# Stick-breaking attention of the last layer taken two heads at a time

## The diff under test

Scores of heads 2p and 2p+1 are issued alternately on the two halves of the array's rows, each into a bank of its own, with three pairs of banks in turn. ScalarE takes Abs, Exp and Ln of both heads in one instruction each (768 columns). VectorE writes `z - sp` back over the scores in PSUM, and `z_after` accumulates its sums on that bank, in two products where there were three; the separate addition and the `ls` tiles go, and ScalarE's second Exp reads the bank. `z_value` alternates the two heads on the two halves of the array's columns, into one bank. Scores of pair 0 move into the middle of unit 10, those of pair 1 ahead of unit 11, and the sums of pair 0 into the middle of unit 11. The modulation columns on VectorE move ahead of the last splits. The part of the first output unit that belongs to a pair follows three pairs later, and the second output unit's split is made in four quarters, one a pair, among the last pairs.

```diff
--- before.py
+++ after.py
-                 [(f"{n}{i}", (384,)) for n in ("az", "ez", "lz", "sp", "lk", "ls", "wz") for i in (0, 1)] +
-                 [("spare", (2048,)), ("tri", (128,)), ("blk", (128,)), ("sbmask", (2, 384))], second)
+                 [(n, (2, 384)) for n in ("az", "ez", "lz")] +
+                 [(f"{n}{i}", (384,)) for n, m in (("sp", 2), ("lk", 4), ("wz", 4)) for i in range(m)] + [("spare", (1280,)), ("tri", (128,)), ("blk", (128,)), ("sbmask", (2, 384))], second)
...
+        def z_bank(h):
+            return bank[2 + 2 * (h // 2 % 3) + h % 2]
...
+            def split_quarter(g, q):
+                if q == 0:
+                    act.wait_ge(landed[g % RING], 16 * (g // RING + 1))
+                    act.wait_ge(unit_done, g - 1)
+                at = slice(512 * q, 512 * q + 512)
+                ins = a.activation(r32(S[f"whi{g % 2}"][:, at]), slot(g, at.start, at.stop), ACT.Copy)
+                ins.then_inc(w_hi if q == 3 else w_half, 1)
...
-            def z_first(h):
-                act.wait_ge(z_ps, h + 1)
-                b = h % 2
-                seq.mark(a.activation(S[f"az{b}"], bank[2 + b][:, 0:384], ACT.Abs))
+            def z_first(pr):
+                act.wait_ge(z_ps, pr + 1)
+                at = 512 * (2 + 2 * (pr % 3))
+                z = psum[:, at:at + 1024].rearrange("p (c q) -> p c q", c=2)[:, :, 0:384]
+                seq.mark(a.activation(S["az"], z, ACT.Abs))
                 seq.wait()
-                seq.mark(a.activation(S[f"ez{b}"], S[f"az{b}"], ACT.Exp, scale=-1.0))
+                seq.mark(a.activation(flat(S["ez"]), flat(S["az"]), ACT.Exp, scale=-1.0))
                 seq.wait()
-                if h >= 2:
-                    act.wait_ge(z_sp, h - 1)
-                a.activation(S[f"lz{b}"], S[f"ez{b}"], ACT.Ln, bias=col("one")).then_inc(z_ln, 1)
+                if pr:
+                    act.wait_ge(z_sp, 2 * pr)
+                a.activation(flat(S["lz"]), flat(S["ez"]), ACT.Ln, bias=col("one")).then_inc(z_ln, 1)
 
             def z_second(h):
-                act.wait_ge(z_arg, h + 1)
-                if h >= 2:
-                    act.wait_ge(z_o, h - 1)
-                a.activation(S[f"wz{h % 2}"], S[f"ls{h % 2}"], ACT.Exp).then_inc(z_w, 1)
+                act.wait_ge(z_af, h + 1)
+                if h >= 4:
+                    act.wait_ge(z_o, h // 2 - 1)
+                a.activation(S[f"wz{h % 4}"], z_bank(h)[:, 0:384], ACT.Exp).then_inc(z_w, 1)
 
             def z_copy(pr):
-                act.wait_ge(z_o, 2 * pr + 2)
-                a.activation(r32(S["oTh"][:, pr, :]), bank[6 + pr % 2][:, 0:256], ACT.Copy).then_inc(z_out, 1)
+                act.wait_ge(z_o, pr + 1)
+                a.activation(r32(S["oTh"][:, pr, :]), bank[1][:, 0:256], ACT.Copy).then_inc(z_out, 1)
+            z_first(0)
             value_out(2)
-            z_first(0)
+            split(UNIT0["l1out"])
             z_first(1)
-            split(UNIT0["l1out"])
+            z_second(0)
+            z_second(1)
             value_out(3)
-            for h in range(1, SBH + 3):
-                if 2 <= h < SBH:
-                    z_first(h)
-                if 0 <= h - 1 < SBH:
-                    z_second(h - 1)
-                if h == 3:
-                    split(UNIT0["l1out"] + 1)
-                if h >= 3 and h % 2 == 1 and (h - 3) // 2 < 8:
-                    z_copy((h - 3) // 2)
+            for pr in range(2, SBH // 2):
+                z_first(pr)
+                z_second(2 * pr - 2)
+                z_second(2 * pr - 1)
+                z_copy(pr - 2)
+                if pr >= 4:
+                    split_quarter(UNIT0["l1out"] + 1, pr - 4)
+            z_second(SBH - 2)
+            z_second(SBH - 1)
+            z_copy(6)
+            z_copy(7)
...
+            dve.wait_ge(mcol_ps, 32)
+            modulation(MCOL_AT[2], 66, 96)
+            v.tensor_copy(small[:, 46:47], col("one")).then_inc(mcol_ready, 1)
             split(G0 + 10)
             head_scale(0, 4)
             split(G0 + 11)
             head_scale(4, 8)
-            dve.wait_ge(mcol_ps, 32)
-            modulation(MCOL_AT[2], 66, 96)
-            v.tensor_copy(small[:, 46:47], col("one")).then_inc(mcol_ready, 1)
             dve.wait_ge(late_in, 64)
 
-            def z_first(h):
+            def z_keep(h):
 
                 b = h % 2
-                z = bank[2 + b][:, 0:384]
-                dve.wait_ge(z_ln, h + 1)
-                v.scalar_tensor_tensor(S[f"sp{b}"], z, 0.0, S[f"lz{b}"], ALU.max, ALU.add).then_inc(z_sp, 1)
+                dve.wait_ge(z_ln, h // 2 + 1)
+                v.scalar_tensor_tensor(S[f"sp{b}"], z_bank(h)[:, 0:384], 0.0, S["lz"][:, b, :], ALU.max, ALU.add
+                                       ).then_inc(z_sp, 1)
                 dve.wait_ge(z_sp, h + 1)
-                if h >= 2:
-                    dve.wait_ge(z_af, h - 1)
-                    dve.wait_ge(z_w, h - 1)
-                v.tensor_tensor(S[f"lk{b}"], S[f"sp{b}"], S["sbmask"][:, 0, :], ALU.mult).then_inc(z_lk, 1)
-                v.scalar_tensor_tensor(S[f"ls{b}"], z, 1.0, S[f"sp{b}"], ALU.mult, ALU.subtract).then_inc(z_ls, 1)
-            def z_second(h):
-                b = h % 2
-                dve.wait_ge(z_af, h + 1)
-                dve.wait_ge(z_ls, h + 1)
-                v.tensor_tensor(S[f"ls{b}"], S[f"ls{b}"], bank[4 + b][:, 0:384], ALU.add).then_inc(z_arg, 1)
+                if h >= 4:
+                    dve.wait_ge(z_af, h - 3)
+                v.tensor_tensor(S[f"lk{h % 4}"], S[f"sp{b}"], S["sbmask"][:, 0, :], ALU.mult).then_inc(z_lk, 1)
+                v.scalar_tensor_tensor(z_bank(h)[:, 0:384], z_bank(h)[:, 0:384], 1.0, S[f"sp{b}"],
+                                       ALU.mult, ALU.subtract).then_inc(z_ls, 1)
+            def split_quarter(g, q):
+                dve.wait_ge(*((w_hi, g - W0 + 1) if q == 3 else (w_half, q + 3)))
+                at = slice(512 * q, 512 * q + 512)
+                ins = v.tensor_tensor(r32(S[f"wlo{g % 2}"][:, at]), slot(g, at.start, at.stop), S[f"whi{g % 2}"][:, at],
+                                      ALU.subtract)
+                if q == 3:
+                    ins.then_inc(w_lo, 1)
             def z_low(pr):
 
                 dve.wait_ge(z_out, pr + 1)
-                v.tensor_tensor(r32(S["oTl"][:, pr, :]), bank[6 + pr % 2][:, 0:256], S["oTh"][:, pr, :],
+                v.tensor_tensor(r32(S["oTl"][:, pr, :]), bank[1][:, 0:256], S["oTh"][:, pr, :],
                                 ALU.subtract).then_inc(z_lo, 1)
-            for h in range(SBH + 4):
-                if h == 1:
-                    z_first(h)
-                    split(UNIT0["l1out"])
-                if 1 <= h <= SBH:
-                    z_second(h - 1)
-                if h < SBH and h != 1:
-                    z_first(h)
-                if h == 3:
-                    split(UNIT0["l1out"] + 1)
-                if h >= 4 and h % 2 == 0 and (h - 4) // 2 < 8:
-                    z_low((h - 4) // 2)
+            z_keep(0)
+            z_keep(1)
+            split(UNIT0["l1out"])
+            for pr in range(1, SBH // 2 + 2):
+                if pr < SBH // 2:
+                    z_keep(2 * pr)
+                    z_keep(2 * pr + 1)
+                if pr >= 2:
+                    z_low(pr - 2)
+                if 4 <= pr < SBH // 2:
+                    split_quarter(UNIT0["l1out"] + 1, pr - 4)
...
+                        if inside is not None:
+                            inside(tt, k)
...
-            def z_scores(h):
-                if h % 4 == 0:
-                    pe.wait_ge(qk_ready, h // 2 + 2)
-                if h >= 2:
-                    pe.wait_ge(z_ls, h - 1)
-                p0, pr = 64 * (h % 2), h // 2
-                q, k = S["qT"][p0:p0 + 64, pr, :], S["kT"][p0:p0 + 64, pr, :]
-                o = bank[2 + h % 2]
-                t.matmul(o[:, 0:T], k[:, 0:P], q, start=True, stop=True)
-                t.matmul(o[:, T:T + P], k[:, P:T], q[:, P:T], start=True, stop=True).then_inc(z_ps, 1)
+            def z_scores(pr):
+                if pr % 2 == 0:
+                    pe.wait_ge(qk_ready, pr + 2)
+                if pr == 1:
+                    pe.wait_ge(mcol_ready, 2)
+                if pr >= 3:
+                    pe.wait_ge(z_w, 2 * pr - 4)
+                for q0, k0, n in ((0, 0, T), (P, P, P)):
+                    for c in range(2):
+                        q, k = (S[n_][64 * c:64 * c + 64, pr, :] for n_ in ("qT", "kT"))
+                        ins = t.matmul(z_bank(2 * pr + c)[:, q0 + k0:q0 + k0 + n], k[:, k0:k0 + P], q[:, q0:q0 + n],
+                                       start=(q0 == 0), stop=False, skip_group_check=True)
+                ins.then_inc(z_ps, 1)
+            def z_after(h):
+                pe.wait_ge(z_lk, h + 1)
+                pe.wait_ge(z_ls, h + 1)
+                o, lk = z_bank(h), S[f"lk{h % 4}"]
```

(91 more changed lines are left out.)

## The program it belongs to

```python
z = jnp.einsum('bhqd,bhkd->bhqk', qb, kb) * scale
strict = k_pos < q_pos
log_keep = jnp.where(strict, jax.nn.log_sigmoid(-z), 0.0)
prefix = jnp.cumsum(log_keep, axis=-1)
after = prefix[..., -1:] - prefix
w = jnp.where(strict, jnp.exp(jax.nn.log_sigmoid(z) + after), 0.0)
outs.append(jnp.einsum('bhqk,bhkd->bhqd', w, vb))
...
x = x + g_m[:, None, :] * (o @ w_out)
```

## Where the time went without the edit

| what | value |
|---|---|
| time, median of 3 runs | 1535.53 us (1534.5 to 1536.56) |
| time of the profiled execution | 1541.87 us |
| its span in the trace | 1540.0 us |
| TensorE busy | 1367.3 us, 89% |
| VectorE busy | 1025.9 us, 67% |
| ScalarE busy | 503.3 us, 33% |
| GpSimd busy | 586.9 us, 38% |
| attention, from the first `z_after` to the second unit of the output projection | 1258.84 to 1319.32 us |

### Profiler output for the unedited kernel

The page is one execution under the profiler, slowest core; times in us unless marked ns, Lnnn a source line. Parts: engine busy times, 40 slices in busy tenths (PEclk is TensorE's granted clock), DMA queues, the critical chain, the costliest instruction groups (busy, mean ns, idle before and its releaser), DMA issues.

```text
span 1540.0 us, 20597 instructions
## 1 busy us (share of the span) xinstructions
PE 1367.3 (89%) x7648; PEld 1030.3 (67%) x7648; DVE 1025.9 (67%) x1830; ACT 503.3 (33%) x848; POOL 586.9 (38%) x630
## 2 busy tenths in 40 slices
PE   8899996888877777877788799999999999999998
PEld 7788995344422222322233299999999986899998
DVE  5996879958465666767444567788776466554544
ACT  2222212211111211231212074543445576444342
POOL 1420155777767777777767300122220002000000
PEclk9999998999999999999999999999999998999999
DMA  9865798999999999999999857589883441344540
GB/s 375 311 231 198 266 402 306 409 409 409 409 411 409 409 409 409 410 409 409 410 409 409 334 210 258 217 306 324 314 291 135 144 148 41 124 165 171 196 163 27
DMA packets 114078, 454.16 MB, mean 295 GB/s; under 512 B 12048, under 2 KB 29600, under 8 KB 100816
## 3 DMA queue, kind: packets, MB, share of 16 engines
q0 software_dynamic: 81616, 297.84, 49.3%
q1 hardware_dynamic: 32384, 155.31, 27.9%
HBM read 452.06 MB, written 1.05 MB: 294 GB/s over the span
## 4 chain that ended last, share of the span: by engine, by line
PE 53%; DMA 25%; DVE 8%; POOL 6%; issue 6%; ACT 1%; SPq 0%; DVEq 0%; POOLq 0%; ACTq 0%
PE psum L2254 16%; DMA arena<-v_d,arena 15%; DMA arena<-u_d,arena 9%; PE psum L1863 8%; PE psum L2268 8%; POOL arena L541 6%; PE psum L2145 3%; PE psum L1806 3%; DVE arena L1397 2%; PE psum L1819 2%; PE psum L2002 2%; PE psum L1894 2%; PE psum L1921 1%; PE psum L2094 1%; PE psum L1803 1%
## 5 line engine op out<-in xcount | busy, mean ns | idle before, releaser
L2145 PE MATMUL psum<-arena 128*128 128x512 f32 x952 | 469.6, 619 | 139.8 <-DMA arena<-v_d,arena 123.9
L2145 PEld LDWEIGHTS psum<-arena 128*128 128x128 f32 x952 | 163.9, 190 | 406.4 <-DMA arena<-v_d,arena 265.7
L1397 DVE CUSTOM_DVE_ANT_0 arena<-arena,psum 128x1024 f32<-128x1024 f32 x256 | 306.1, 1219 | 187.8 <-DMA arena<-u_d,arena 186.9
L541 POOL DMA_INDIRECT arena<-u_d,arena x256 | 242.8, 948 | 141.2 <-issue 54.6
L541 POOL DMA_INDIRECT arena<-v_d,arena x256 | 241.6, 944 | 80.0 <-issue 68.3
L1065 DVE TENSOR_TENSOR wlo<-ring,whi 128x2048 fp32r<-128x2048 f32 x69 | 158.1, 2292 | 86.4 <-ACT whi L609 86.4
L776 ACT ACTIVATE arena<-ident,arena 128x128 f32<-128x128 f32 x238 | 89.5, 397 | 364.4 <-PE psum L2145 325.5
L2254 PE MATMUL psum<-xh,whi 128*128 128x256 f32 x704 | 202.1, 287 | 1.6 <-DVE xl L1059 1.4
L2254 PE MATMUL psum<-xl,whi 128*128 128x256 f32 x704 | 199.2, 283 | 0.0
L2254 PE MATMUL psum<-xh,wlo 128*128 128x256 f32 x704 | 199.1, 283 | 0.0
L609 ACT ACTIVATE whi<-ring 128x2048 fp32r<-128x2048 f32 x69 | 131.2, 1902 | 23.7 <-PE psum L1863 18.9
(11 more groups left out here) (310 smaller groups left out, 2302.7 us busy)
## 6 DMA issues: line engine op xcount, KB each, us to landing
ring<-w_ffn SPq DMA_DIRECT2D x44, 1536.0 KB, 6.8
second<-w_ada POOLq DMA_DIRECT2D x64, 384.0 KB, 6.2
arena<-w_ada SPq DMA_DIRECT2D x50, 384.0 KB, 8.3
ring<-w_inproj SPq DMA_DIRECT2D x14, 1024.0 KB, 8.0
ring<-w_qkv SPq DMA_DIRECT2D x12, 1024.0 KB, 4.8
ring<-w_l0in SPq DMA_DIRECT2D x10, 1024.0 KB, 6.0
ring<-w_peerq SPq DMA_DIRECT2D x6, 1024.0 KB, 8.4
sq<-w_ada SPq DMA_DIRECT2D x14, 384.0 KB, 6.8
```

What stands on the lines that cost most here:

```text
L541: g.indirect_dma_start(S["rows"][:, p % GRING, :], None, u_d if kind == "u" else v_d, bass.IndirectOffsetOnAxis(S["idx"][:, n // SLOTS, n ...
L1397: v.tensor_tensor_reduce(row, row, xrow[n // SLOTS], 1.0, 0.0, ALU.mult, ALU.add, S["act"][:, n // SLOTS, n % SLOTS:n % SLOTS + 1]).then_i ...
L2145: ins = t.matmul(vacc[tt][:, at], S["diag"][:, c % DIAGS, :], row[:, at], start=(n % SLOTS == 0), stop=(n == LAST_PE[tt]))
```

## Timing with the edit

New time over old: 0.9877, so faster.

The changed kernel takes 1518.07 us (median of 4 runs, 1517.62 to 1519.2) against 1536.05 us in the same comparison (1534.5 to 1538.34): a ratio of 0.9877, 95% interval 0.9857 to 0.9897, or 18.0 us less. Its profiled execution took 1518.4 us, with a span of 1516.5 us. Its trace has line 2345 for the sums, 2336 for the scores, 2357 for the product with the values, 2395 for the first output unit and 1884 for the second.

What follows compares the result with a forecast made beforehand. The prediction took a loop through TensorE and VectorE to bound the attention; 2, about 8, 24 and 7 us made 41, 19 less than 60.5, with 3 given back for low clock: 1519.5 us, between 1512 and 1529.

Steps and rivals of the forecast that it cites:

- bound by a loop through TensorE and VectorE, not by any one engine: Attention before the change: sums, VectorE's addition, softplus and mask, next sums, claimed to pace each head at 2.87 us.
- 4.8 us a pair: Claimed period of a pair of heads in the changed attention, where two heads took 5.74 us.
- 4.4 to 6: Estimated TensorE time in us a pair in the changed attention, according to how far the array's halves overlap.
- 60.5 us for the stage: Length taken for the old attention, from the first sums to the second output unit.
- 41 us: Claimed length of the changed attention, first sums to second output unit, 19 us less than before.
- 3 us more for a low clock: Allowance in the changed attention: 3 us given back because new waits may bring the low clock again.
- the sums inside the projection's last unit: Start of the changed attention: 2 us of sums inside unit 11.
- the way from there to the end of the third pair's sums: Early part of the changed attention: about 8 us until the third pair's sums are through.
- the other five pairs: Pairs after the third in the changed attention: five at 4.8 us, 24 us.
- the tail: End of the changed attention: 7 us, with only 18 of the first output unit's 48 products left.
- The rival path: Changed attention: no overlap, low clock for all seven pairs, some 90 us, kernel about 1565 us; chance of slower 0.03.

## Afterwards

### Why the prediction was right, and where its steps failed

The forecast was 1519.5 us, between 1512 and 1529; the kernel takes 1518.07 us against 1536.05. The side and the size were right. The reading of what bound the stage was not, and two terms were off in ways that largely cancelled.

**The main cause is TensorE's own time.** The forecast began with "bound by a loop through TensorE and VectorE, not by any one engine". The loop was there, 2.87 us from the sums of one head to those of the next, but TensorE filled nearly all of it. For two heads that is some 5.1 of 5.74 us if the idle time of the weight load, about 0.3 us a head, is taken off, and some 5.4 us if the spacing of its groups is added up where they waited for nothing (1.08 us for sums, 0.79 for values, 0.84 for scores). The wait stands in the timeline of the kernel before, at the weight load of the sums:

```profile
1307.33 0.30 PEld L2337 LDWEIGHTS psum<-second 128*128 128x128 f32 x2 [0.30 <-DVE second L1733]
```

With the changed kernel's heads taken apart on TensorE again in five of eight pairs, the addition still gone, TensorE was busy 7.00 of 7.00 us, a pair took 5.93 us where the changed kernel takes 4.52 in heads 8 to 14 (each with 0.71 us of products of the output unit in it), and the kernel lost 6.6 us. That is the largest single part of the 18.0 us. Two heads' scores, on the two halves of the array's rows, take 0.85 us; one head's take 0.85 us too. The value products, on the two halves of its columns, take 0.80 to 0.82 and 0.79 us. The Trainium skill bears on this in "TensorEngine Tiling (Array Packing)", sections Theoretical Speedup and Key Properties: a dimension of at most 64 may gain up to two times, and tiles work independently of each other. At the full factor the pair costs what one head costs, and this case's traces agree.

**The addition out of the loop was the smaller term.** The forecast put the step from 5.74 us to its 4.8 us a pair on the opened loop. With the separate addition put back and the pairs kept, the kernel lost 2.7 us, and the period went from 4.55 to 5.16 us with VectorE busy 6.90 of 7.00 us. The two parts need each other: without the overlap TensorE holds the pair at 5.9 us, without the in-place sum VectorE holds it at 5.2. No run shortened TensorE's products in the old order; since scores and values did not stand in the old loop, little gain is likely there, but that is argued and not shown. The forecast of 4.8 us a pair, against 4.55 measured (head 4 to head 14, 1266.09 to 1288.85 us), was near because its range for TensorE, "4.4 to 6", had the right figure at its low end (a pair without a wait of TensorE takes 4.3 us, 1275.29 to 1279.59): the overlap was whole.

**The rest of the 18 us.** Each of these is what the changed kernel lost with one part undone. With the first output unit's products put behind the last sums it lost 3.9 us, for they no longer hide in the pairs' waits, and a stretch of the loop fell to a granted clock of 0.78. With the next unit's split made in one piece among the first pairs it lost 2.4 us, 1.3 of them seen as a stall in the attention. With the early start undone it lost 0.6 us, which is inside the spread of the runs. With the losses for heads apart and for the addition that is 16.2 of the 18.0 us; such losses need not add up, and three of the eight pairs were never taken apart. In the attention of the traces alone the losses are 5.8 us for heads apart, 4.7 for the output products, 3.0 for the addition and 1.3 for the split. By stretches, the second trace of the kernel before against the changed one, the gain is 6.0 us up to the sums of head 4, 4.3 in heads 4 to 7, 3.7 in heads 8 to 13, and 4.7 from there to the second output unit. No run accounts for the first 6.0 us: the early start undone gave back 0.6 us, and the whole split, which stood there in the kernel before, cost 1.3 us of attention where it was put back, behind head 5.

**The baseline was mis-sized.** The forecast took 60.5 us for the stage from one trace, whose execution took 1541.87 us, and subtracted the saving from a median of 1535.53. A second trace of the kernel before, with a span of 1534.4 against 1540.0 us, has 56.3 us. Of the difference of 4.2 us, all lies in heads 4 to 7, where the clock was at the 1.2 GHz level for longer in the first trace (17.7 against 13.5 us). The forecast put the new stretch at 41 us and 3 us more for a low clock; it measured 37.6 us (40.4 less 2.86 us of the projection's own products in it), with the clock at 1.00 throughout. Term by term, the sums inside the projection's last unit took 1.7 us where the forecast had 2, the way from there to the end of the third pair's sums 8.4 where it had 8, the other five pairs 22.8 where it had 24, the tail 4.6 where it had 7, and the low clock nothing where it had 3. The saving in the stage, by the second trace, is 56.3 less 37.6, 18.7 us, beside 17.9 us between the spans; 60.5 less 44 gave 16.5, and 19 less 3 in the forecast's rounding 16. Too long a stage before and too long a stage after largely cancelled, and that was luck. How often the long stretch comes is open: two traces do not say.

**Why the low clock is gone.** In both traces of the kernel before it followed one wait of TensorE of 2.4 us, behind a whole split of 1.90 us on ScalarE and 2.29 us on VectorE. The changed kernel has neither, and its longest wait of TensorE among the pairs is 1.33 us. With the split back in one piece the clock stayed at 1.00, but the wait behind it was only 1.30 us, so that run did not bring back the wait of 2.4 us and does not test it. With the output products moved away the clock fell without that split, after waits of 1.33 and 0.42 us. So the low clock does not need the split. Which of the parts keeps the clock up was not separated, and stays open.

**The rival path.** The forecast's slower case, no overlap and the low clock for all pairs, gave 1565 us. With the overlap undone in five pairs the clock stayed at 1.00 and the kernel took 1524.7 us, still 11.8 us faster than the kernel before in the same comparison (1536.47 us): in this run, with three pairs still overlapping, the two conditions did not come together.

### What to carry to other kernels

Before a period is put down to a loop, add up each engine's own time within it: here a loop of 5.74 us for two heads held 5.1 to 5.4 us of TensorE, so opening the loop alone could save at most 0.3 to 0.6 of the 1.2 us a pair that the change saved. Products that use half of the array's rows or columns belong next to their partners on the other half; the order within the pair did not matter (1517.98 against 1518.07 us). Subtract a saving only from the execution that its rows come from: here the profiled one was 6.3 us above the median.

### What the runs showed of the hardware

A pair's matmuls on the two halves of the array overlapped just as well when all of one head's came first (0.86 us for eight records) as when they alternated (0.85 us); neighbourhood was enough.

VectorE's masking product, which reads two operands from SBUF, took 0.56 us alone and up to 0.97 us where GpSimd's mask ran; the instructions beside it with one operand in PSUM kept their 0.55 us. Timeline of the changed kernel, VectorE and GpSimd:

```profile
1282.79 1.72 POOL L572 TENSOR_TENSOR second<-second 128x256 f32<-128x256 f32 x2 [3.23 <-ACT second L1028]
...
1282.96 0.97 DVE L1750 TENSOR_TENSOR second<-second 128x384 f32<-128x384 f32 x1
1283.85 0.55 DVE L1751 SCALAR_TENSOR_TENSOR psum<-psum,second 128x384 f32<-128x384 f32 x1
...
1284.89 0.56 DVE L1750 TENSOR_TENSOR second<-second 128x384 f32<-128x384 f32 x1
```

The Trainium skill has this in "SBUF — State Buffer", section Who interferes with whom: a VectorE instruction with two SBUF inputs contends with a GpSimd instruction that reads SBUF. The trace agrees, with 0.2 to 0.4 us lost in the first head of each of the last six pairs; the forecast had no term for it.
